# Turning a block of probabilities right behind the scores in two attention loops

## The edit

In both loops `pe_turn` moves up, from behind the product with V to the place right behind the scores of the same i, ahead of the first half of the dense tile. No instruction is added or removed, and the programs of the other engines stay as they are.

```diff
@@ first loop
                         pe_scores(pe, u0 + s, i, qr[s % 2], kr[s % 2], slice(0, P), selected)
+                    if s >= 1:
+                        pe_turn(pe, v0 + s - 1, i, p_of(P_DSA, (s - 1) % 2))
                     pe_tm_tile(pe, ("cq", "ck", "cv")[s // 2], l, 4 * (s % 2) + i, 0, 4)
...
                         pe_pv(pe, v0 + s - 1, i - 1, vr[(s - 1) % 2], po[(s - 1) % 2], i == 1, False)
-                    if s >= 1:
-                        pe_turn(pe, v0 + s - 1, i, p_of(P_DSA, (s - 1) % 2))
                     if s < 3 and i == 1:
@@ second loop
                         pe_score_diff(pe, l, s, i)
+                    if s >= 1:
+                        pe_turn(pe, v0 + s - 1, i, p_of(P_DIFF, (s - 1) % 2))
+                    if s < 4:
                         pe_tile_part(pe, "cgate", l, 2 * s + i // 2, 2 * (i % 2), 4)
...
                         pe_pv_tm(pe, v0 + s - 1, i - 1, vr[(s - 1) % 2], po[(s - 1) % 2])
-                    if s >= 1:
-                        pe_turn(pe, v0 + s - 1, i, p_of(P_DIFF, (s - 1) % 2))
                     if s < 3 and i == 1:
```

## What the kernel has to compute

```python
def _dsa(q, k, v, iq, ik, iw, qn_g, kn_g):       # first loop: 4 heads of 128
    ...
    logits = jnp.einsum('bqhd,bqshd->bhqs', qb, k_sel) * DSA_HD ** -0.5
    logits = jnp.where(valid[:, None], logits, -jnp.inf)
    p = jax.nn.softmax(logits, axis=-1).astype(v.dtype)
    return jnp.einsum('bhqs,bqshd->bqhd', p, v_sel)

def _diff(q, k, v, qn_g, kn_g, lq1, lk1, lq2, lk2, lambda_init):   # second loop: 4 heads of 2 x 64
    ...
    logits = jnp.einsum('bqhcd,bshcd->bhcqs', qb, k) * DIFF_HD ** -0.5
    p = jax.nn.softmax(jnp.where(allowed, logits, -jnp.inf), axis=-1)
    attn = (p[:, :, 0] - lam * p[:, :, 1]).astype(v.dtype)
    return jnp.einsum('bhqs,bshd->bqhd', attn, v)
```

## The kernel as it stood

| what | value |
|---|---|
| time, median of 3 | 2183.5 us (2183.08 to 2184.16) |
| the profiled execution: time, span | 2182.32 us, 2180.5 us |
| TensorE matmul busy | 2073.7 us, 95% |
| VectorE busy | 1141.7 us, 52% |
| ScalarE busy | 892.0 us, 41% |
| GpSimd busy | 335.2 us, 15% |
| mean granted TensorE clock | 0.967 of full speed |

### Profiler output for the unedited kernel

The page is one execution under the profiler, slowest core; times in us unless marked ns, Lnnn a source line. Parts: engine busy times, 40 slices in busy tenths (PEclk is TensorE's granted clock), DMA queues, the critical chain, the costliest instruction groups (busy, mean ns, idle before and its releaser), DMA issues. The chain is left out here.

```text
span 2180.5 us, 29393 instructions
## 1 busy us (share of the span) xinstructions
PE 2073.7 (95%) x11739; PEld 1764.3 (81%) x11747; DVE 1141.7 (52%) x1809; ACT 892.0 (41%) x1452; POOL 335.2 (15%) x178
## 2 busy tenths in 40 slices
PE   5999999889999998999999999999999999999997
PEld 5977777678787777898898798877798899788886
DVE  3656564246355364479445655442479545565452
ACT  4345455233333234343444445333443344545341
POOL 1010000212012021035110010220134201010210
PEclk9999999979999997999999999998999999999999
DMA  4211111313222223222122022223122212122221
GB/s 169 97 64 41 57 55 62 116 41 108 83 96 80 94 96 116 78 78 97 59 78 97 27 85 90 93 97 116 58 78 97 72 65 97 39 71 88 97 96 58
DMA packets 24308, 179.09 MB, mean 82 GB/s; under 512 B 2816, under 2 KB 3456, under 8 KB 3712
## 3 DMA queue, kind: packets, MB, share of 16 engines
q1 hardware_dynamic: 22752, 164.24, 22.1%
q10 hardware_dynamic: 1440, 13.24, 1.6%
HBM read 171.18 MB, written 6.29 MB: 81 GB/s over the span
## 5 line engine op out<-in xcount | busy, mean ns | idle before, releaser
L248 DVE TENSOR_TENSOR wlo<-wraw,whi 128x2048 fp32r<-128x2048 f32 x128 | 296.3, 2316 | 365.0 <-ACT whi L243 364.4
L254 PE MATMUL pp<-hhi,whi 128*128 128x512 f32 (+1 forms) x1096 | 444.3, 405 | 12.1 <-POOL hlo L450 11.9
L256 PE MATMUL pp<-hhi,wlo 128*128 128x512 f32 (+1 forms) x1096 | 432.2, 394 | 0.0
L255 PE MATMUL pp<-hlo,whi 128*128 128x512 f32 (+1 forms) x1096 | 431.9, 394 | 0.0
L254 PE MATMUL pp<-whi,hhi 128*128 128x256 f32 x1344 | 394.5, 294 | 0.2
L255 PE MATMUL pp<-wlo,hhi 128*128 128x256 f32 x1344 | 381.8, 284 | 0.0
L256 PE MATMUL pp<-whi,hlo 128*128 128x256 f32 x1344 | 381.5, 284 | 0.0
L243 ACT ACTIVATE whi<-wraw 128x2048 fp32r<-128x2048 f32 x152 | 289.6, 1906 | 0.0
L254 PE MATMUL pp<-split,whi 128*128 128x512 f32 x624 | 254.8, 408 | 23.9 <-POOL split L2193 10.0
L254 PEld LDWEIGHTS pp<-whi,hhi 128*128 128x128 f32 x1344 | 259.2, 193 | 12.9 <-issue 7.2
L255 PEld LDWEIGHTS pp<-wlo,hhi 128*128 128x128 f32 x1344 | 259.2, 193 | 0.5
(11 more groups left out here) (347 smaller groups left out, 2560.5 us busy)
## 6 DMA issues: line engine op xcount, KB each, us to landing
wraw<-weights SPq DMA_DIRECT2D x152, 1024.0 KB, 4.8
out_t<-xT ACTq DMA_DIRECT2D x2, 2048.0 KB, 6.3
xT<-out_t ACTq DMA_DIRECT2D x2, 2048.0 KB, 8.3
xT<-x_t SPq DMA_DIRECT2D x1, 2048.0 KB, 7.6
work<-cmp_w ACTq DMA_DIRECT2D x1, 2048.0 KB, 7.4
xT<-x_t ACTq DMA_DIRECT2D x1, 2048.0 KB, 8.2
out_t<-xT SPq DMA_DIRECT2D x1, 2048.0 KB, 6.3
work<-small ACTq DMA_DIRECT2D x3, 128.0 KB, 4.8
```

Source lines behind the costliest of these rows:

```text
L248: nc.vector.tensor_tensor(wlo[:, slot, :], wraw[:, slot, :], whi[:, slot, :].bitcast(F32), ALU.subtract).then_inc(w_lo, 1)
L254: nc.tensor.matmul(out_ap, ah, bh, start=start, stop=False)
L255: nc.tensor.matmul(out_ap, ah, bl, start=False, stop=False)
L256: return nc.tensor.matmul(out_ap, al, bh, start=False, stop=stop)
```

## Expected

TensorE, busy 95% of the span, was taken to set the time in both loops. Stalls of 6 x 1.2 + 6 x 1.4 = 15.6 us plus 1 us at s = 4 gave 2183.5 + 16.6 = 2200 us, range 2193 to 2206.

## Timing with the edit

The kernel now needs 0.97% more time.

The changed kernel took 2204.7 us (median; 2203.8 to 2205.9) against 2183.7 us before, a ratio of 1.0097 with a 95% interval of 1.0079 to 1.0114: 21 us slower. The profiled execution took 2205.9 us with a span of 2204.1 us.

A forecast was written before the change was run, and what follows sets the result against it.

The forecast's parts named there:

- The main cause: Turns of i = 0, both loops: TensorE waits for the previous head's last row, finished only after the maximum; 15.6 us.
- The first loop, 6 x 1.2 us: Turn of i = 0 at s = 1, 2, 3, each layer: holds TensorE from 1065.13 to about 1066.3, 1.2 us each.
- The second loop, 6 x 1.4 us: Turn of i = 0 at s = 1, 2, 3, each layer: about 1.4 us more each, 0.4 us being paid already.
- At s = 4: No scores come first and half a tile stands between: 0.5 us added for each second loop, 1 us in all.
- The other side: ScalarE and VectorE get turned blocks earlier, removing later waits and giving back 16 us and more: 2180 us; faster 0.04.

## Review

### Why the prediction was right, and which term it missed

The forecast was 2200 us, 16.6 us slower. The kernel became 21.0 us slower (2204.7 against 2183.7 us), within the range of 2193 to 2206. The mechanism was right. The sum left out the clock and had the second loop too small; that the range still held, with 1.3 us to spare, is in part luck.

**The main cause stands as forecast.** At i = 0, the first block of a step, the turn needs the last row of the previous head, and VectorE finishes that row only after the maximum of the scores that have just been issued. Behind the half tile this latency was hidden; right behind the scores TensorE, which sets the time, waits for it: 18.4 us at 14 places where it had waited 0.6 us at two. With the turn of i = 0 alone put back, and those of i = 1 to 3 left early, the kernel took 2181.4 us against 2183.6 before. With all turns early but the row finished ahead of the maximum it took 2185.3 us; in the first loop the waits were gone, and 6.1 us were left in the second, where VectorE was busy with other work. Only the late row makes the early turn dear.

**The first loop, 6 x 1.2 us (three steps in two layers): right.** With the change in that loop alone the kernel took 7.3 us more, and each of its six blocks, from the scores of i = 0 to those of i = 1, is 1.2 us longer in the trace of the whole change.

**The second loop, 6 x 1.4 us: too small.** The forecast had 1.85 us from the place of the dense product to the end of the row, and took 0.4 us of it as paid already at every step, because in the trace of the kernel before the turn at s = 1 starts right behind its row; the wait shown there is 0.29 us. That held at s = 1 only, where the block became 1.34 us longer when the clock stayed whole. At s = 2 and 3 the last product with V stands between the half tile and the turn, no wait had been there, and the full 1.7 us was new: at s = 2 of layer 0 the block from the scores of i = 0 to those of i = 1 is 1.73 us longer. At s = 3 the stall is 1.77 us. That makes about 9.7 us instead of 8.4.

**The clock was left out of the sum.** Behind four of the six stalls of 1.72 to 1.77 us in this loop the granted clock fell to half for some 3.4 us, and those blocks are longer by 1.6 us more (3.33 against 1.73, or 2.95 against 1.34): 6.4 us in that profile. The Trainium skill, "TensorE: Matmul & The Clock Gate", Part 1, lists two states of this clock, an idle one of 1.2 GHz and a busy one of 2.4 GHz. The trace agrees, with 1.00 and 0.50 granted and dense products 0.23 and 0.43 us apart. With three dense products (0.69 us) put ahead of the turn the stalls fell to 0.96 to 1.02 us and no fall was left behind a turn of these loops, which became 10.5 us shorter together, 4.0 by the stalls and 6.4 by the falls. The median fell by 6.8 us only: in that profile a stretch that neither kernel touches took 3.4 us longer, with 5.8 us more at half the clock.

So the falls behind the stalls are shown in the trace, but not all of their 6.4 us is a loss of the whole kernel. The mean granted clock is 0.9655 over the four executions of the changed kernel, 0.9670 over 23 of the kernel before, and 0.9670 over four with the three products ahead. With two levels, 1.00 and 0.50, the time at half the clock is twice what the mean lacks of 1, times the span: 152, 144 and 145 us. So the changed kernel spends some 7 to 8 us more at half the clock than either, not the 13.6 us of its four falls. At 1.6 us for each 3.4 us this is worth about 3.5 us, an estimate.

**At s = 4**, where no scores come first, 0.5 us for each second loop were forecast, a figure for which no row was given, and the waits are 0.95 and 0.91 us; the first loop has none there, as forecast.

**The other side did not come.** The forecast's strongest way out was that ScalarE and VectorE, fed earlier, would take later waits away and give the 16 us back. There was no such wait to take: before the change TensorE was busy for 92.42 of 92.75 us of the second loop of layer 0, and idle nowhere in the first. The blocks of i = 1 to 3, whose turns also moved, became 0.8 us shorter in all.

In the profiles the terms add up to 7.2 + 9.7 + 1.9 + 6.4 - 0.8 = 24.4 us, against 23.6 us between the two spans. With 3.5 us for the clock in place of 6.4, by the estimate from all executions, they make 21.5 us, against 21.0 us between the medians.

### What to carry to other kernels

On an engine that sets the time and runs its program in order, independent work ahead of a dependent instruction is what hides the latency of its operand: before moving the instruction forward, find when its operand is done, on the other engine's timeline, and price each place of the loop by itself, since the first step need not stand for the next. If an early place is wanted, move the producer first: VectorE had been idle for 1.97 us ahead of the maximum in the first loop, and with the row finished there, and likewise in the second loop, the kernel took 2185.3 us in place of 2204.7. A wait of TensorE can cost more than its length, so look at the granted clock behind it, and in the stretches that the change does not touch.

### What the runs showed of the hardware

TensorE's granted clock fell to 0.50 within about 1.2 us after stalls of 1.72 to 1.77 us, although the engine had been dense again since the stall's end, and rose after 3.4 us; it did so behind four such stalls of six, at unlike steps in the two layers. Behind the 34 shorter stalls of these loops, 0.8 to 1.4 us in the kernels tried here, no fall was seen.

A stretch of the same work took 421.6 to 425.1 us in the six profiles, in the order of its time at half the clock, 24.9 to 30.7 us. So a difference of 3 us between two profiles need not lie in what was changed.
